# Moving six weight casts of an eight-core streaming encoder to the second pass, and its sample convolution to VectorE

**Profiler page.** How to read it: one execution, slowest core, us unless ns; L and a number is a source line. 1 busy time by engine, 2 the same in 40 slices (tenths; PEclk the granted TensorE clock), 3 DMA queues, 4 the chain that set the end, 5 groups by cost and what they waited for, 6 DMA issues and landing times.

```text
span 3403.4 us, 51690 instructions; the slowest of 8 cores (3397.0 to 3403.4 us)
## 1 busy us (share of the span) xinstructions
PE 3340.8 (98%) x16995; PEld 1575.1 (46%) x16995; DVE 2452.8 (72%) x4112; ACT 1184.6 (35%) x1931; POOL 120.1 (4%) x185
## 2 busy tenths in 40 slices
PE   6999999999999999999999999999999999999999
PEld 3545444444444444444444444444444444444444
DVE  5367678686877868688686877868687786878742
ACT  4431432414333251432415234241433325243231
POOL 2011010000000000000000000000000000000000
PEclk9999999999999999999999999999999999999999
DMA  9789897566474554646456474554647456454533
GB/s 207 175 166 187 264 186 230 185 180 220 148 232 150 178 208 158 223 149 219 166 162 221 146 234 150 194 193 156 213 160 238 149 163 215 154 208 149 193 133 125
DMA packets 189418, 628.49 MB, mean 185 GB/s; under 512 B 65933, under 2 KB 103877, under 8 KB 135015
## 3 DMA queue, kind: packets, MB, share of 16 engines
q1 hardware_dynamic: 68295, 471.97, 39.5%
q0 software_dynamic: 65200, 137.42, 17.2%
q10 hardware_dynamic: 55664, 15.80, 2.6%
HBM read 586.30 MB, written 64.53 MB: 191 GB/s over the span
## 4 chain that ended last, share of the span: by engine, by line
PE 92%; ACT 4%; DMA 2%; issue 1%; DVE 1%; POOL 0%; SPq 0%; DVEq 0%; ACTq 0%; POOLq 0%
PE ps L531 58%; PE ps L807 18%; PE ps L756 6%; PE ps L727 3%; PE ps L612 3%; DMA ring<-w_ffn_in 1%; ACT ycsb L1011 1%; PE ps L581 1%; PE ps L522 1%; ACT RR L855 1%; PE ps L718 1%; ACT L1011 1%; ACT L855 1%; DMA bsb<-b_s 1%; PE ps L794 1%
## 5 line engine op out<-in xcount | busy, mean ns | idle before, releaser
L531 PE MATMUL ps<-hT,ring 128*128 128x512 bf16 (+1 forms) x9792 | 2042.8, 370 | 7.8 <-DMA ring<-w_ffn_in 3.6
L531 PEld LDWEIGHTS ps<-hT,ring 128*128 128x128 bf16 x9792 | 934.6, 98 | 1092.5 <-issue 15.9
L1073 DVE SCALAR_TENSOR_TENSOR acc<-gl,wcol,acc 128x512 f32<-128x512 bf16 x1740 | 1188.7, 747 | 0.0
L807 PE MATMUL ps<-ring,RR 128*128 128x512 bf16 x2772 | 601.1, 379 | 0.1
L855 ACT ACTIVATE RR<-ps 128x512 bf16<-128x512 f32 x374 | 209.4, 580 | 820.6 <-PE ps L531 820.3
L807 PEld LDWEIGHTS ps<-ring,RR 128*128 128x128 bf16 x2772 | 271.0, 98 | 326.9 <-issue 0.3
L1337 DVE TENSOR_TENSOR RR<-ps,RR 128x512 bf16<-128x512 f32 x374 | 246.5, 664 | 236.8 <-PE ps L531 236.7
L835 ACT ACTIVATE junk<-xa 128x1024 bf16<-128x1024 f32 x135 | 142.8, 1058 | 760.4 <-DVE xa L1350 561.4
L855 ACT ACTIVATE RR<-ps,vcol 128x512 bf16<-128x512 f32 x340 | 216.8, 671 | 209.4 <-PE ps L531 208.8
L756 PE MATMUL ps<-ring,hT 128*128 128x512 bf16 x1008 | 220.2, 379 | 0.5 <-DVE hT L1296 0.5
L1128 DVE BATCH_NORM_STATS2 st<-ps 128x6 f32<-128x512 f32 (+1 forms) x130 | 90.9, 699 | 89.0 <-PE ps L612 59.2
(11 more groups left out here) (126 smaller groups left out, 1746.9 us busy)
## 6 DMA issues: line engine op xcount, KB each, us to landing
ring<-wscr SPq DMA_DIRECT2D x396, 1024.0 KB, 4.9
xst<-xp POOLq DMA_DIRECT2D x15, 2048.0 KB, 24.4
yp<-xa POOLq DMA_DIRECT2D x60, 512.0 KB, 6.2
xa<-xp POOLq DMA_DIRECT2D x15, 2048.0 KB, 14.2
wscr<-ring SPq DMA_DIRECT2D x27, 1024.0 KB, 9.6
ring<-wscr SPq DMA_DIRECT2D x30, 768.0 KB, 4.3
ring<-w_ffn_in POOLq DMA_DIRECT2D x40, 512.0 KB, 15.1
ring<-w_in POOLq DMA_DIRECT2D x16, 512.0 KB, 31.0
```

The source lines that it names most:

```text
L531: ins = pe.matmul(psf(b, width(m)), lhsT=W[:, kc, w0:w0 + 128], rhs=h[:, kc, cols(m)], start=(kc == 0), stop=(kc == 7))
L807: ins = pe.matmul(psf(b), lhsT=RR[:, j, tcol(m, i)], rhs=W[:, kk, :], start=(j == 0), stop=(j == NJ - 1))
L1073: dve.scalar_tensor_tensor(out=ycsb[:, cc, 0:TP] if k == KW - 1 else a, in0=src, scalar=w, in1=a, op0=ALU.mult, op1=ALU.add).then_inc(s_cv ...
```

**Starting point.**

| | before |
|---|---|
| time, median of 3 | 3755.77 us (3409.26 to 4082.5) |
| the profiled execution's own time | 3404.98 us |
| its span, slowest core | 3403.4 us |
| spans of the eight cores | 3397.0 to 3403.4 us |
| granted TensorE clock | 0.996 to 0.998 |
| busy: TensorE / VectorE / ScalarE / GpSimd | 98% / 72% / 35% / 4% |
| TensorE busy in the first 85 us | 58.32 us |
| TensorE busy from 500 to 600 us | 98.83 us |
| bytes moved | 628.49 MB, mean 185 GB/s |

**Task.**

```
z = rmsnorm(x, g_mix) @ w_in + b_in            # a_lin, a_gate, u, v, ga, gb: 4096 columns
xc = concat([conv_hist, a_lin * sigmoid(a_gate)])
yc = depthwise_causal(xc, w_dw) + b_dw         # 31 taps, 512 channels
y_a = silu(layernorm(yc)) @ w_a_out + b_a_out
y_b = (u * spatial_gating(layernorm(v), tril(w_s), b_s)) @ w_b_out   # chunks of 128 rows
x = x + (sigmoid(ga) * y_a + sigmoid(gb) * y_b) @ w_o
gu = rmsnorm(x, g_ffn) @ w_ffn_in              # 2 x 2816 columns
x = x + (silu(gu[:2816]) * gu[2816:]) @ w_ffn_out
y = rmsnorm(x, g_final)                        # conv state and layer-normed v are outputs too
```

**Change tried.**

`keep_pass` returns the second pass for ga0, ga1, gb0, gb1, b_out and a_out, so they are cast from float32 in passes 0 and 1 and written back in pass 1. The sample convolution becomes a loop of VectorE operations. The transposes of the convolution output (yt) stand behind gb's second column group. The small loads at the start get semaphores of their own and a later place, the spatial weights move behind v, `lin` of the first pass goes stream by stream, v's bias of the first pass is written by ScalarE for the prompt, and some buffers are placed elsewhere.

```diff
@@ keep_pass
             if name in ("fu0", "fu1", "fu2", "fu3", "fu4"):
+                return min(1, NIT - 1)
+            if name in ("ga0", "ga1", "gb0", "gb1", "b_out", "a_out"):
                 return min(1, NIT - 1)
@@ order of the stages on TensorE
-        order += [("hist", 0, 0), ("wsm", 0, 0)]
-        order += [("lin", m, i) for i in range(4) for m in ITERS[0]]
-        order += [("rowsum", 0, 0), ("wss", 0, 0)]
+        order += [("lin", m, i) for m in ITERS[0] for i in range(4)]
...
                 order += [("v", m, i) for m, i in T2]
+                order += [("hist", 0, 0), ("wsm", 0, 0)]
             order += [("u", m, i) for m in M for i in range(4)]
             if t == 0:
-                order += [("conv", m, i) for m in M for i in range(4)]
+                order += [("rowsum", 0, 0)]
+                order += [("conv", m, i) for m in M if m != S for i in range(4)]
+                order += [("wss", 0, 0)]
...
             order += [("sgu", m, i) for m, i in T2]
-            order += [("gb", m, i) for i in range(4) for m in M]
+            order += [("gb", m, i) for i in range(2) for m in M]
+            order += [("yt", m, i) for m, i in T2]
+            order += [("gb", m, i) for i in range(2, 4) for m in M]
             if t == 0:
                 order += [("xT", m, i) for m, i in tiles(1)]
-            order += [("yt", m, i) for m, i in T2]
             order += [("gb", m, i) for i in range(4, 8) for m in M]
@@ history, TensorE
-                pe.wait_ge(d_late, 16 * 3)
+                pe.wait_ge(d_cch, 16)
@@ ScalarE, first pass
-                    conv_bias(M[1])
...
+                if t + 1 == NIT:
+
+                    act.activation(out=sd[:, 1, 4:5], in_=epst[:], func=AF.Sqrt)
@@ VectorE, first pass
+            def conv_sample():
+
+
+                sums = gnb[1][:, 0:512].rearrange("p (c t) -> p c t", t=128)
+                v4 = lambda a: a.rearrange("p (s r) -> p s r", r=32)
+                for s in range(TAPS):
+                    k, cc = s // 4, s % 4
+                    src = gls[:, cc, 0:248].rearrange("p (s r) -> p s r", r=62)[:, :, k:k + 32]
+                    a = v4(sums[:, cc, :])
+                    w = wcol[:, cc, k:k + 1]
...
+                    dve.wait_ge(s_cvs, 4 * (k - 1) + cc + 1)
+                    dve.scalar_tensor_tensor(out=v4(ycsb[:, cc, cols(S)]) if k == KW - 1 else a,
+                                             in0=src, scalar=w, in1=a, op0=ALU.mult,
+                                             op1=ALU.add).then_inc(s_cvs, 1)
...
                     v_rows(0)
-                if t == 0:
+                    spatial_weights()
+                    conv_sample()
+                    spatial_rows()
                     x_normal(tiles(1))
@@ SyncE, start
-            sp.wait_ge(d_x0[SLOTS[S][0]], 16)
+
+            sp.wait_ge(landing(0), ring_landed(0))
             sp.dma_start(out=wsn[:], in_=w_s.rearrange("g t s -> t g s")).then_inc(d_ws, 16)
-            sp.dma_start(out=hst[0:120, :], in_=cch).then_inc(d_late, 16)
-            sp.dma_start(out=bzb[:], in_=b_in[1536:2048].partition_broadcast(128)).then_inc(d_late, 16)
+            sp.dma_start(out=hst[0:120, :], in_=cch).then_inc(d_cch, 16)
+            sp.dma_start(out=bzb[:], in_=b_in[1536:2048].partition_broadcast(128)).then_inc(d_bz, 16)
+            sp.wait_ge(landing(1), ring_landed(1))
             sp.dma_start(out=bsb[:], in_=b_s.rearrange("g t -> (g t)").partition_broadcast(
-                128)).then_inc(d_late, 16)
+                128)).then_inc(d_bs, 16)
```

More of the change, by code:

```diff
@@ L182, in build_program @@
         stf = sb("stf", [128, CC], F32)
-        hst = glf[:].rearrange("p a b -> p (a b)")
+        hst = yctm[:].rearrange("p a b -> p (a b)").bitcast(F32)[:, 0:CC]
         ring = sb("ring", [128, 4, 4096], BF16)
@@ L210, in build_program @@
         ps = es.enter_context(nc.psum_tensor("ps", [128, 8, 512], F32))
-        wsn = vhat[:, 0, :].rearrange("p (g s) -> p g s", s=128)
-        wsTf = vhat[:, 1, :].rearrange("p (g s) -> p g s", s=128)
+        ybin32 = ybin[:].rearrange("p a b -> p (a b)").bitcast(F32)
+        wsn = ybin32[:, 0:512].rearrange("p (g s) -> p g s", s=128)
+        wsTf = ybin32[:, 512:1024].rearrange("p (g s) -> p g s", s=128)
         wdwr = stf
@@ L239, in build_program @@
         d_cst = sem("d_cst")
-        d_late = sem("d_late")
+        d_cch = sem("d_cch")
+        d_bz = sem("d_bz")
+        d_bs = sem("d_bs")
         d_ws = sem("d_ws")
@@ L556, in history, with spatial @@
                 ins.then_inc(pe_["hist"], 1)
+            def spatial(stage):
+                b = take_bank(stage, 0, 0)
+                for g in range(4):
+                    ins = pe.transpose(out=ps[:, b, g * 128:(g + 1) * 128], in_=wsn[:, g, :],
+                                       identity=ident_f[:])
+                ins.then_inc(pe_[stage], 1)
             def state_groups(t):
@@ L574, in conv_diag @@
                     for k in range(KW):
[L575 to L582, removed]
+                        ins = pe.matmul(psf(b, T), lhsT=diag(cc, k), rhs=gl[:, cc, k:k + T],
+                                        start=(k == 0), stop=(k == KW - 1))
                     ins.then_inc(pe_["conv"], 1)
@@ L587, in conv_rows @@
                 if t == 0:
-                    pe.wait_ge(ev_["conv"], cnt("conv", ITERS[0][-1], 3))
+                    pe.wait_ge(ev_["conv"], cnt("conv", ITERS[0][0], 3))
+                    pe.wait_ge(s_cvs, TAPS)
                 else:
@@ L604, in v_groups @@
                 for m, i in tiles(t):
-                    if t > 0:
-                        pe.wait_ge(s_vb, tcnt(m, i) - len(tiles(0)))
+                    if m == S:
+                        pe.wait_ge(d_bz, 16)
+                    else:
+                        pe.wait_ge(s_vb, tcnt(m, i) - (1 if t > 0 else 0))
                     b = take_bank("v", m, i)
-                    if t == 0:
+                    if m == S:
                         pe.matmul(psf(b), lhsT=ident_f[:], rhs=bzb[:], start=True, stop=False,
@@ L614, in v_groups, with gb_groups @@
                     ins.then_inc(pe_["v"], 1)
-            def gb_groups(t, hh):
-                W = weights(t, "gb%d" % hh)
-                for i in range(4):
+            def gb_groups(t, c0, c1):
+                W = weights(t, "gb%d" % (c0 // 4))
+                for c in range(c0, c1):
                     for m in ITERS[t]:
-                        project("gb", m, hh * 4 + i, W, i * 128)
+                        project("gb", m, c, W, (c % 4) * 128)
             pe.wait_ge(c_idb, 1)
@@ L635, in tensor_program @@
             gate_groups(0, weights(-1, "a_gate"))
[L636 to L642, removed]
-            W = weights(-1, "a_lin")
[L644 to L657, removed]
+            W = weights(-1, "a_lin")
+            for m in ITERS[0]:
+                for i in range(4):
+                    project("lin", m, i, W, i * 128)
             for t in range(NIT):
@@ L663, in tensor_program @@
                     v_groups(0)
+                    history()
+                    pe.wait_ge(l_mask, 1)
+                    spatial("wsm")
                 W = weights(t, "u")
@@ L668, in tensor_program @@
                 if t == 0:
+                    pe.wait_ge(ev_["wsm"], 1)
+                    b = take_bank("rowsum", 0, 0)
+                    for g in range(4):
+                        ins = pe.matmul(ps[:, b, g * 128:(g + 1) * 128], lhsT=ones_f[:],
+                                        rhs=wsTf[:, g, :], start=True, stop=True)
+                    ins.then_inc(pe_["rowsum"], 1)
                     pe.wait_ge(l_dgd, 83)
                     pe.wait_ge(l_dga, 41)
-                    pe.wait_ge(ev_["hist"], 1)
-                    for m in M:
-                        conv_diag(m)
+                    conv_diag(M[0])
+                    pe.wait_ge(l_mask2, 1)
+                    spatial("wss")
                     state_groups(0)
@@ L692, in tensor_program @@
                     ins.then_inc(pe_["sgu"], 1)
-                gb_groups(t, 0)
+                gb_groups(t, 0, 2)
+                conv_rows(t)
+                gb_groups(t, 2, 4)
                 if t == 0:
@@ L696, in tensor_program @@
                         to_hT("xT", m, i)
-                conv_rows(t)
-                gb_groups(t, 1)
+                gb_groups(t, 4, 8)
                 pe.wait_ge(ev_["yt"], cnt("yt", *tiles(t)[-1]))
@@ L911, in state_rows, with gb_sigmoids @@
                                        func=AF.Copy).then_inc(ev_["state"], 1)
-            def gb_sigmoids(t, hh):
-                for i in range(4):
+            def gb_sigmoids(t, c0, c1):
+                for c in range(c0, c1):
                     for m in ITERS[t]:
-                        c = hh * 4 + i
                         gated("gb", m, c, RR[:, 8 + c, cols(m)], AF.Sigmoid, col("b_in", 24 + c))
@@ L923, in v_bias @@
             def v_bias(t):
```

(81 more changed lines are left out.)

**Effect.** The kernel now needs 1.6% more time.

| | before | after |
|---|---|---|
| time, median of 6 | 3411.96 us (3407.56 to 4082.5) | 3465.21 us (3451.12 to 3882.98) |
| ratio, after to before | | 1.0157, 95% interval 1.0144 to 1.0170: slower, by less than 2% |
| the profiled execution's own time | 3404.98 us | 3451.12 us |
| its span, slowest core | 3403.4 us | 3449.6 us |
| middle of its eight cores' spans | 3400.7 us | 3436.6 us |

The account below looks back on a forecast made before the run. TensorE was taken to bound the kernel, hardly idling after the first 85 us. The terms summed as 3405 - 15 + 43 + 10 = 3443 us; the prediction was 3440 us, range 3405 to 3475.

Parts of the forecast that it names:

- The 15 us saved in the first pass: First pass: sample convolution off TensorE, history transpose no longer holding the queue, six write-backs fewer; 15 us saved in all.
- 7 us of sample matmuls: First pass: the sample stream's convolution leaves TensorE, taking away 124 matmuls, 58 ns apart, 7 us.
- 6 us wait for a late broadcast: First pass: the history transpose no longer holds TensorE's queue, 6 us; some may become waiting for the next cast.
- six write-backs less: Six write-backs leave the crowded first pass, where a feed-forward weight came 2.4 us late.
- VectorE's 124 operations fit beside the prompt convolution: First pass: VectorE takes over 124 small operations beside 27 us of prompt convolution on TensorE; expected to fit.
- The wait for ga0: Second pass: ga0, wanted near 372 us, lands near 415 us behind the xa and xst loads; a 43 us stall.
- The other five casts: Second pass: the next five casts, each followed by a 9.0 us write-back, compete; 2 us each, 10 us.
- The way to over 2% slower: Second pass: six casts do not overlap, each stage waits 14 us, 70 us added, 3503 us; chance 0.09.

**Why the prediction was right about the casts and wrong about the first pass.**

The main cause of the measured slowdown, 1.57% by the timed runs and 36 us by the middles of the cores' spans, is the casts of the second pass: TensorE stands 33 to 36 us on every core until the first of them, ga0, has landed. With the six weights written back in the first pass again and everything else of the change in place, the kernel ran at 0.9968 of the time before; with that edit alone on the kernel before, at 1.0116, and TensorE had the same wait for ga0, 34.5 us.

- **The 15 us saved in the first pass** is the step that failed. The forecast took away 7 us of sample matmuls and a 6 us wait for a late broadcast, and a little more for six write-backs less. Measured, the second pass began at 364.2 us instead of 363.2 on the mean of the eight cores, so that nothing was saved; on core 2 it began 6.5 us later. The 7 us of sample matmuls did go. The 6 us wait was that of one core: 6.3 us on core 5, 0.2 us on core 2, at most 1.5 us on the other six. In their place TensorE waited on core 2 for 5.9 us for v's bias (5.7 to 12.4 us over the eight cores), which ScalarE now writes only after its diagonal matrices, and 5.3 us, instead of 1.7, for GpSimd's mask of the spatial weights, which VectorE's convolution shut out. Matmuls behind the waits ran slower too: the first pass's ga took 18.8 us instead of 17.3. Six write-backs less bought nothing: the kernel before with only the six casts and write-backs moved began its second pass at 363.4 us. That VectorE's 124 operations fit beside the prompt convolution was wrong: they ran for some 33 us, to 107 us, and TensorE had to wait for their end. A pause in them let the mask through in 0.9 us, and TensorE then waited 3.9 us for VectorE instead. No run takes the wait for v's bias out alone; on core 2 TensorE wanted v's weight at 49.0 us and it landed at 50.7, so some 1.7 of the 5.9 us would have stood without the bias.
- **The wait for ga0** was forecast as 43 us, because its cast stands on GpSimd's queue behind the row stores and the loads of xa and xst. It measured 34.8 us on core 2. The mechanism is shown: a kernel with only ga0 cast in the second pass lost 31.6 us by the middle of its cores' spans, and one with the six casts issued ahead of the stores had no wait for ga0. The size was 8 us too long. The load of xa was issued at 382.6 us and not at 388.5, which was another core's time; xst landed 16.6 us after issue and not 23.7, a time taken where SyncE's weight reads ran beside it; ga0 came 8 us behind xst and not 2, at 408 us and not 415. The Trainium skill, "DMA: Bandwidth & Descriptors", section "Two DMAs through the same engine are not ordered", says that descriptors of one queue on one DMA engine start in order but are pipelined; this trace agrees, as xa, xst and ga0 landed in the order of issue, at 393, 400 and 408 us.
- **The other five casts** were put at 10 us in all. Against the kernel with only ga0 cast in the second pass they cost 12 us by the middles of the spans. On core 2 their own waits were 0.8 + 2.4 + 2.7 = 6.0 us, one stage ran 1.7 us slower, and ga0's wait was 2.9 us longer beside them. The way to over 2% slower, casts that do not overlap at all, 70 us, did not come about.
- **The clock** was left out. While TensorE stood, its granted clock fell to 0.50, the lower of its two levels, 1.2 GHz, and the 32 matmuls behind the wait took 9.57 us instead of 7.07. The Trainium skill, "TensorE: Matmul & The Clock Gate", section "What's actually happening", describes these two levels and the fall after idleness; the trace agrees.
- **A gain was missed.** In the passes behind the second the changed kernel is 10.3 us faster on the mean of the eight cores (9.7 on core 2). The transposes of the convolution output stand 16 matmuls earlier; 4.0 us of waits for their normalized rows are gone over 13 passes, and 1.9 us of those for silu. Where the other 4 us come from stays open, and no run has the new order alone.
- **The sum.** On the mean of the eight cores: first pass +1.0, the stretch with the casts +46.1, the rest -10.3, together +36.8 us. The forecast was -15 + 43 + 10 = +38. That these are close is luck: the first pass came out 16 us worse, the casts 7 us and the passes behind 10 us better than forecast. On core 2 the three parts are +6.5, +44.7 and -9.7, together the 41.5 us between the spans of 3397.0 and 3438.5 us. The timed runs, 3465 us, lie further above the 3440 forecast, since in most of them some cores were a further 15 to 30 us late, as some are in 6 of 18 later executions of the kernel before. Why stays open; in the kernel with the six weights kept in the first pass such cores had a granted clock of 0.79 to 0.86 from 100 to 300 us and lost their time there.

**What to carry to other kernels.**

A load deferred to a later pass must be costed at its place in the queue: ask when its issuing engine gets there and what stands ahead of it, not only how many bytes it adds. Here one weight, wanted 7 us into the pass, stood behind a chain that ends 18 us into it and 4 MB of loads, and cost 32 us alone; moving the casts ahead repaired that wait and delayed the stores and loads in exchange. And work taken off the bound engine only helps if the engine that gets it is done before the next wait for it.

**What was not expected of the hardware.**

A GpSimd instruction of 0.6 us (masking 128x512 float32) took 17.9 to 22.2 us on the eight cores of the changed kernel, where VectorE ran operations with two SBUF inputs back to back, and ended within a microsecond of the last of them. With one pause of 0.7 us in VectorE's sequence it took 0.9 us on core 2, and 0.6 to 5.4 us over the eight cores; where it took longest it had started some 5 us before the pause. The Trainium skill, "SBUF — State Buffer", section "SBUF: two separate sides", states that a VectorE operation with two SBUF inputs and a GpSimd operation that reads SBUF need a shared port pair that one of them holds for its whole instruction while the other fully blocks; the run with the pause agrees.

Eight half-stage casts issued together, behind 4 MB of loads on the same queue, landed after 19.6 to 50.1 us (median 32.0) on core 2. The same kind of transfer took 12.2 us (median) where it was issued a pair at a time.
